# A hybrid attention and convolution layer on eight cores: two steps of K's third block in the ramp, K's later blocks, weights, evictions and index key in another order

### Which function is being tuned?

```python
def reference(x, norm_pre_g, w_in, conv_w, w_out, norm_post_g):
    xn = rms_norm(x, norm_pre_g)                      # x: 1024 x 1024, float32
    (h, b_gate, c_gate, z_conv, q, k, v, z_attn,
     q_idx, k_idx, w_idx) = split(xn @ w_in)          # 8 parts of 512, then 256, 64, 4
    y_conv = b_gate * causal_conv3(c_gate * h) * silu(z_conv)
    q, k, q_idx, k_idx = rope_partial(...)            # first 16 of 64 dims of each head
    score = sum_h w_idx[h] * relu(q_idx[h] . k_idx)   # 4 index heads, chunk-causal
    sel = top_k(score, 256)                           # 256 keys for each query
    o = softmax(q . k[sel] / 8) @ v[sel]              # 8 heads of 64
    y = concat(y_conv, o * silu(z_attn)) @ w_out
    return x + rms_norm(y, norm_post_g)
```

### What does the change do?

K's third block of columns gets its first two steps of the contraction (k = 0 and 1) in the ramp; for that the first 256 columns of the third weight unit, laid out by column block, are loaded (128 KB) and split ahead of the second block of x. The second and third blocks of x are rounded in halves, the second is also loaded in halves, and the matmuls on the rounded part no longer wait for the rest of x. K's fourth unit is loaded before the last four row tiles, the rest of block three is computed ahead of block four, with the index logits between, and three of Q's units between block four's halves; Q's last unit goes into V. The index query is evicted without the norm, whose square goes into the index weights. The index key's copy stands between the two roundings of its query's weights. GpSimd takes over four small tables, part of the index key's rest and the second copy of the index query. In the search the jobs stand at other steps (V's last two tiles both in the last), the scaling of h stands one operation later, and the attention's lists of steps are changed.

```diff
-K_UNITS = (0, 1, 2, 6)
+K_UNITS = (0, 1, 2, 3)
 Q_BLOCK, H_BLOCK, C_BLOCK, ZA_BLOCK, ZC_BLOCK, B_BLOCK = range(6)
 BLOCK_COL = {"q": 4 * DC, "h": 0, "c": 2 * DC, "zc": 3 * DC, "b": DC, "za": 7 * DC}
-Q_UNITS = (3, 4, 5, 7)
-V_UNITS = tuple(range(8, 12))
+Q_UNITS = (4, 5, 6, 8)
+V_UNITS = (7, 9, 10, 11)
...
+EARLY = slice(0, 2 * P)
+SECOND_PARTS = (slice(2 * P, HALF), slice(HALF, 2 * HALF))
...
-W5.0 W5.1 S3 O3 W5.2 T4 W5.3 T5 Y O4 F0 F1 T6 O5 F2 T7 F3 O6 F4 O7 F5 G0 G1 G2""")
-
-
-
-
-ACT_STEPS = steps("""h21 h22 h23 h24 e0 e1 h25 t0 e2 ta e3 t1 g0 g1 o0 h28 t2 o1 e4 g2 h29 tc e5 t3 g3 o2 h30 h31 h32 h33 o3 e6 g4 g5
-t4 e7 h34 t5 h35 o4 g6 h36 t6 h37 o5 g7 h38 t7 h39 o6 o7""")
-
-
-
-
-DVE_STEPS = steps("""u m0 m1 m2 p0 m3 r0 r1 ga p1 o0 r2 m4 p2 r3 o1 m5 gz p3 r4 o2 r5 m6 o3 m7 p4 gb r6 yq p5 o4 p6 r7 o5 p7 o6 o7""")
+W5.0 W5.1 T4 S3 O3 W5.2 W5.3 T5 Y O4 F0 F1 T6 O5 F2 T7 F3 O6 F4 O7 F5 G0 G1 G2""")
...
+ACT_STEPS = steps("""h21 h22 h23 h24 e0 e1 h25 t0 e2 ta e3 t1 g0 g1 o0 h28 h29 h30 t2 o1 e4 g2 h31 tc e5 t3 g3 o2 h32 t4 h33 h34 o3 e6 g4 g5
+e7 t5 h35 o4 h36 g6 t6 h37 o5 g7 h38 t7 h39 o6 o7""")
...
+DVE_STEPS = steps("""u m0 m1 m2 p0 m3 r0 r1 ga p1 o0 r2 m4 p2 r3 o1 y1 m5 gz p3 r4 o2 r5 p4 m6 m7 o3 y3 gb yq p5 r6 o4 p6 r7 o5 y5 p7 o6 o7 y7""")
...
-TASKS = {3: ["P"], 7: ["R4", "R5"], 8: ["R6", "R7"], 10: ["B"], 17: ["Q", "V0"], 18: ["V1"], 19: ["V2"], 21: ["V3"],
-         24: ["V4"], 27: ["V5"], 28: ["H20"], 30: ["V6"], 31: ["V7"]}
+TASKS = {2: ["H7"], 3: ["H8"], 4: ["R4", "R5"], 5: ["H9"], 6: ["H10"], 7: ["R6", "R7"], 9: ["P", "H11"], 12: ["B"], 18: ["Q", "V0"], 19: ["V1"], 20: ["V2"], 22: ["V3"],
+         25: ["V4"], 28: ["V5"], 29: ["H20"], 31: ["V6", "V7"]}
...
-                sp.dma_start(first_b[:], t_in["first_b"]).then_inc(first_loaded[1], 16)
+                sp.dma_start(first_b[:, X_B], t_in["first_b"][:, X_B]).then_inc(first_loaded[1], 16)
+                sp.dma_start(unit_raw(K_UNITS[2])[:, EARLY], t_in["units"][K_UNITS[2]][:, EARLY]).then_inc(early_loaded, 16)
+                sp.dma_start(first_b[:, X_B.stop:], t_in["first_b"][:, X_B.stop:]).then_inc(first_loaded[2], 16)
...
-                load_unit(2)
+                sp.dma_start(unit_raw(2)[:, EARLY.stop:], t_in["units"][2][:, EARLY.stop:]).then_inc(unit_loaded[2], 16)
...
+                load_unit(3)
                 for t in range(4, TILES):
                     load_rows(t)
 
                 sp.wait_ge(S["ki_sum"], 2)
                 sp.dma_start(ks[0:RH, :], kk[RH:ROT, :]).then_inc(S["ki_swapped"], 16)
                 sp.dma_start(ks[RH:ROT, :], kk[0:RH, :]).then_inc(S["ki_swapped"], 16)
-                load_unit(3)
...
+                for n in (7, 8, 9, 10):
+                    load_unit(n)
                 gather_k(0)
+                load_unit(11)
                 gather_k(1)
-                load_unit(8)
-                load_unit(7)
-                load_unit(9)
-                load_unit(10)
                 for a, table in enumerate((rotC, rotS)):
                     sp.dma_start(table[ROT:P, :], t_in["rot"][a][ROT:P, :]).then_inc(S["tables_loaded"], 16)
-                load_unit(11)
...
-            pool.wait_ge(S["ki_rope"], 3)
-            for n in range(2):
-                cols = slice(n * HALF, (n + 1) * HALF)
-                g.tensor_scalar(kiH[0:HD, cols], kk[0:HD, cols], 1.0, None, ALU.mult).then_inc(S["ki_hi"], 1)
-
-            pool.wait_ge(S["ki_lo"], 2)
-            for n in range(3, 10):
-                split_unit(n)
-            for n in (10, 11):
-                pool.wait_ge(*unit_arrived(n))
-                g.tensor_scalar(unit_hi(n), unit_raw(n), 1.0, None, ALU.mult).then_inc(S["v_w_hi"], 1)
+            g.tensor_tensor(unit_lo(2)[:, a], unit_raw(2)[:, a], unit_hi(2)[:, a].bitcast(F32), ALU.subtract).then_inc(S["k2_lo"], 1)
+            pool.wait_ge(*unit_is_hi(2))
+            g.tensor_tensor(unit_lo(2)[:, b], unit_raw(2)[:, b], unit_hi(2)[:, b].bitcast(F32), ALU.subtract).then_inc(S["w_lo"], 1)
+            split_unit(3)
+
+            pool.wait_ge(S["w_lo"], 4)
+            pool.wait_ge(S["qi_hi"], 1)
+            g.tensor_scalar(qiH[HD:P, :, :], qiH[0:HD, :, :].bitcast(F32), 1.0, None, ALU.mult).then_inc(S["qi_hi"], 1)
+            halo = rstd[:, TILES - 2:TILES - 1]
+            pool.wait_ge(S["qi_hi"], 2)
+            pool.wait_ge(S["rstd_ready"], 1)
+            g.tensor_scalar(wI[:], w_raw[:], own, own, ALU.mult, ALU.mult).then_inc(S["wI_ready"], 1)
+            g.tensor_scalar(half_rstd[:], own, 0.5, None, ALU.mult)
+            g.tensor_scalar(half_rstd2[:], own, 0.5, own, ALU.mult, ALU.mult)
+            g.tensor_scalar(r2_diag[:, HALO:OWN], ident[:], own, own, ALU.mult, ALU.mult).then_inc(S["r2_built"], 1)
+            g.tensor_scalar(r2_diag[:, 0:HALO], ident[:, P - HALO:P], halo, halo, ALU.mult, ALU.mult).then_inc(S["r2_built"], 1)
+            pool.wait_ge(S["r2_built"], 2)
+            pool.wait_ge(S["ki_hi"], 2)
+            g.tensor_tensor(kiH[HD:P, HALF:SEQ], kk[0:HD, HALF:SEQ], kiH[0:HD, HALF:SEQ].bitcast(F32), ALU.subtract).then_inc(S["ki_rest"], 1)
+            pool.wait_ge(S["ki_rest"], 1)
+
+            for n in range(4, 12):
...
+            k_second(0, 2)
+
+            for k in range(1, HALVES):
+
+                if k == 1:
+                    pe.wait_ge(S["wi_lo"], 2)
+                    pe.wait_ge(S["first_lo"], 2)
+                if k == 2:
+                    pe.wait_ge(*unit_is_split(0))
                 for n in range(2):
-                    pe.wait_ge(S["x_lo"], 2 * k + n + 1 if k < 2 else k + 3)
                     cols = slice(n * HALF, (n + 1) * HALF)
-                    mm(pb[n], wi2[:, k, :], xh[:, k, cols], start=False, stop=False)
-                    i = mm(pb[n], wi2[:, k, :], xl[:, k, cols], start=False, stop=(k == KB - 1))
+                    at = [k_columns(0, cb, k) for cb in range(2)]
+                    pe.wait_ge(S["x_hi"], 2 * k + n + 1)
+                    mm(ki_bank(n), wi2[:, k, :], xh[:, k, cols], start=False, stop=False)
+                    for cb in range(2):
+                        mm(k_bank(cb, n), unit_hi(0)[:, at[cb]], xh[:, k, cols], start=False, stop=False)
+                    for cb in range(2):
+                        mm(k_bank(cb, n), unit_lo(0)[:, at[cb]], xh[:, k, cols], start=False, stop=False)
+                    pe.wait_ge(S["x_lo"], 2 * k + n + 1)
+                    mm(ki_bank(n), wi2[:, k, :], xl[:, k, cols], start=False, stop=False)
+                    for cb in range(2):
+                        mm(k_bank(cb, n), unit_hi(0)[:, at[cb]], xl[:, k, cols], start=False, stop=False)
+                if k == 1:
+                    k_second(1, 2)
...
+            k_second(2, 2)
+            k_second(3, 2, (0,))
             pe.wait_ge(S["iq_rope"], 6)
             for h in range(IH):
                 i = nc.tensor.transpose(pb[2][:, h * P:(h + 1) * P], iq[:, h * HD:h * HD + P], ident[:])
             i.then_inc(S["qiT_psum"], 1)
-            k_second(0, 3)
-            k_second(1, 3)
-
-            pe.wait_ge(S["ki_lo"], 2)
+            k_second(3, 2, (1,))
+            k_second(4, 2)
+            k_second(5, 2, (0,))
+            norm_rows(0)
+            k_second(5, 2, (1,))
+            norm_rows(1)
+            k_second(6, 2, (0,))
+
+            pe.wait_ge(S["ki_lo"], 1)
             pe.wait_ge(S["qi_hi"], 2)
             pe.wait_ge(S["qi_lo"], 2)
+            logits(0)
+            k_second(6, 2, (1,))
+            k_second(7, 2, (0,))
+            pe.wait_ge(S["ki_rest"], 1)
+            for j in (1, 2):
+                pe.wait_ge(S["k_raw"], j)
+                logits(j)
+            logits(3)
+            k_second(7, 2, (1,))
+            logits(4)
+            k_second(0, 3, (0,))
+            logits(5)
+            logits(6)
+            k_second(0, 3, (1,))
+            logits(7)
+            for k in (1, 2, 3):
+                k_second(k, 3)
...
+                if n == 0:
+                    own_unit(Q_BLOCK, 3, 7)
+                if n == 1:
+                    pe.wait_ge(S["q_ready"], 1)
+                    pe.wait_ge(S["r2_built"], 2)
+                    mm(pb[7][:, 0:OWN], ones[:], r2_diag[:], start=True, stop=True).then_inc(S["r2_psum"], 1)
...
+            act.wait_ge(early_loaded, 16)
+            A(unit_hi(2)[:, EARLY], unit_raw(2)[:, EARLY], ACT.Copy).then_inc(S["early_hi"], 1)
+            act.wait_ge(first_loaded[2], 16)
             round_ki(1)
             round_first(1)
-            act.wait_ge(x_loaded[1], 16)
             for n in range(2):
+                act.wait_ge(x1_loaded[n], 16)
...
+            round_iq(0)
             for n in range(2):
                 act.wait_ge(S["ki_psum"], n + 1)
-                A(ks[0:HD, half[n]], pb[n][HD:P, :], ACT.Copy).then_inc(S["ki_tmp"], 1)
+                A(ks[0:HD, half[n]], ki_bank(n)[HD:P, :], ACT.Copy).then_inc(S["ki_tmp"], 1)
+            round_iq(1)
+            round_unit(2)
+            round_unit(3)
             square_rows(4)
```

(123 more changed lines are left out.)

130 lines of the change are left out of this document (57 added, 73 removed).

### What does the profiler show before the change?

The page is one execution under the profiler, slowest core; times in us unless marked ns, Lnnn a source line. Parts: engine busy times, 40 slices in busy tenths (PEclk is TensorE's granted clock), DMA queues, the critical chain, the costliest instruction groups (busy, mean ns, idle before and its releaser), DMA issues.

```text
span 191.7 us, 2851 instructions; the slowest of 8 cores (189.5 to 191.7 us)
## 1 busy us (share of the span) xinstructions
PE 180.7 (94%) x968; PEld 150.5 (79%) x968; DVE 132.7 (69%) x334; ACT 122.3 (64%) x218; POOL 116.7 (61%) x67
## 2 busy tenths in 40 slices
PE   6986999999999999999999999999999999889980
PEld 6854888898777888888888888999688677679970
DVE  0526921748986676998689999998485866886353
ACT  4449585984893736445464668784767689877560
POOL 1022200506559798984904999942999848999910
PEclk9999999999999999999999999999999999999999
DMA  7899999969736946947246269953857567387002
GB/s 179 204 289 345 335 328 291 359 188 250 233 67 222 286 121 189 269 68 162 84 71 172 92 190 307 281 209 113 254 210 245 173 202 228 118 195 245 1 0 109
DMA packets 13438, 37.78 MB, mean 197 GB/s; under 512 B 2144, under 2 KB 4320, under 8 KB 13424
## 3 DMA queue, kind: packets, MB, share of 16 engines
q1 hardware_dynamic: 13280, 37.34, 65.1%
q10 hardware_dynamic: 144, 0.26, 0.4%
HBM read 34.39 MB, written 0.52 MB: 182 GB/s over the span
## 4 chain that ended last, share of the span: by engine, by line
PE 83%; DMA 6%; POOL 2%; DVE 2%; ACT 2%; issue 1%; SPq 1%; DVEq 0%; ACTq 0%
PE banks L593 19%; PE banks L594 19%; PE banks L595 19%; PE banks L687 7%; DMA xraw<-xT 6%; PE banks L865 4%; PE banks L850 4%; PE banks L839 3%; POOL wlo L515 2%; PE banks L676 2%; PE banks L634 2%; PE banks L635 1%; PE banks L723 1%; PE banks L724 1%; DVE xl L1089 1%
## 5 line engine op out<-in xcount | busy, mean ns | idle before, releaser
L515 POOL TENSOR_TENSOR wlo<-wraw,whi 128x1024 fp32r<-128x1024 f32 x25 | 59.5, 2401 | 21.8 <-ACT whi L908 13.4
L593 PE MATMUL banks<-whi,xh 128*128 128x512 f32 x72 | 28.2, 392 | 0.0
L595 PE MATMUL banks<-whi,xl 128*128 128x512 f32 x72 | 28.0, 390 | 0.0
L594 PE MATMUL banks<-wlo,xh 128*128 128x512 f32 x72 | 28.0, 389 | 0.0
L908 ACT ACTIVATE whi<-wraw 128x1024 fp32r<-128x1024 f32 x23 | 23.7, 1053 | 6.5 <-DMA wraw<-units 6.3
L593 PE MATMUL banks<-xh,whi 128*128 128x512 f32 x60 | 23.7, 394 | 0.1
L594 PE MATMUL banks<-xl,whi 128*128 128x512 f32 x60 | 23.4, 390 | 0.0
L595 PE MATMUL banks<-xh,wlo 128*128 128x512 f32 x60 | 23.4, 390 | 0.0
L1006 ACT ACTIVATE junk_low<-key,cand 128x512 bf16<-128x512 f32 x16 | 11.6, 723 | 11.1 <-DVE cand L1250 7.8
L1006 ACT ACTIVATE junk_high<-key,cand 128x512 bf16<-128x512 int16 x16 | 11.5, 722 | 10.3 <-DVE cand L1250 10.3
L595 PEld LDWEIGHTS banks<-whi,xl 128*128 128x128 f32 x72 | 13.5, 188 | 2.9
(11 more groups left out here) (225 smaller groups left out, 444.7 us busy)
## 6 DMA issues: line engine op xcount, KB each, us to landing
wraw<-units SPq DMA_DIRECT2D x30, 512.0 KB, 4.8
rows<-x_rows SPq DMA_DIRECT2D x8, 512.0 KB, 16.9
xraw<-xT SPq DMA_DIRECT2D x7, 512.0 KB, 12.9
more_raw<-units SPq DMA_DIRECT2D x5, 512.0 KB, 4.6
whi_raw<-units SPq DMA_DIRECT2D x4, 512.0 KB, 6.0
iqraw<-w_iq SPq DMA_DIRECT2D x2, 520.0 KB, 21.5
adm<-admit SPq DMA_DIRECT2D x2, 512.0 KB, 5.8
xg<-own_T SPq DMA_DIRECT2D x1, 520.0 KB, 6.1
```

What stands on the lines that cost most here:

```text
L515: g.tensor_tensor(unit_lo(n), unit_raw(n), unit_hi(n).bitcast(F32), ALU.subtract).then_inc(S["w_lo"], 1)
L593: mm(acc, lh, rh, start=first, stop=False)
L594: mm(acc, lh, rl_, start=False, stop=False)
L595: return mm(acc, ll, rh, start=False, stop=last)
```

### How long did it take before?

| | before |
|---|---|
| time, median of 3 runs | 193.7 us (193.45 to 193.87) |
| the profiled execution, span of its slowest core | 191.7 us |
| spans of the eight cores | 189.5 to 191.7 us |
| PE busy | 180.7 us (94%) |
| DVE busy | 132.7 us (69%) |
| ACT busy | 122.3 us (64%) |
| POOL busy | 116.7 us (61%) |
| read from HBM | 34.39 MB |
| share of PE in the chain that ended last | 83% |

### What was expected?

The prediction took the kernel to be bound by TensorE almost everywhere. It summed 193.7 - 2.3 (ramp) - 0.5 (attention) = 190.9 us, with a range of 189.0 to 193.5 us.

### Did it help?

About level: a run takes 0.47% less time than it did.

| | before | after |
|---|---|---|
| time, median of 19 runs each | 193.7 us | 192.84 us |
| ratio of the runs, 95% interval | | 0.9953 (0.9936 to 0.9969) |
| profiled execution, slowest core | 191.7 us | 190.1 us |
| spans of its eight cores | 189.5 to 191.7 us | 188.3 to 190.1 us |
| PE busy | 180.7 us (94%) | 181.0 us (95%) |

The kernel became faster by 0.47%, 0.9 us. Forecast were 190.9 us, 2.8 us less, with a range from 189.0 us up that holds the result; the size was off by a factor of three. In some executions the cores of one die, or of both, run at a lower granted clock and the time is 210 us or more; ratios, times behind them and mean spans leave these out, and where a trace is one of them, a core of the undisturbed die is shown. First the page of the kernel after: its span, busy time, and the chain that ended last.

The account below looks back on a forecast made before the run.

Parts of the forecast that it names:

- TensorE bounds the kernel, and only its waits can be won: Whole kernel: TensorE nine tenths busy or more from 20 to 175 us but for small gaps; gains only where it waits.
- The ramp, 2.3 us: Between 10 and 20 us: two k steps of K's third block move into gaps of some 2.4 us, saving 2.3 us.
- the 0.4 us that the bytes alone gave: In the ramp: the extra 128 KB ahead of x cost about 0.4 us of transfer at 300 to 330 GB/s.
- The lead survives the middle: Between ramp and attention: solid matmul work in either order, the search's spare time and earlier start together covering the lead.
- The search has 1 us to spare and starts earlier: At the search's end: VectorE idles 0.90 us before the first masking, so about 1 us to spare; the search starts earlier.
- three reasons for an earlier search: Search: same count of K steps before index logits, 1.4 us of tables to GpSimd, 0.69 us of h's scaling off the chain.
- The attention, 0.5 us: Between 150 and 170 us: TensorE idles 1.3 us; separated products and earlier fourth transposes may return 0.5 us.
- The other side: a later norm, roundings in the search's early steps: Strongest case for slower: norm set back 1.6 us, roundings delay ScalarE's counts in the search; 194.5 us, chance of slower 0.10.
- five waits of 1 us: In the search's early steps: roundings ahead of ScalarE's counts wait for transfers, five times 1 us, less the spare time.

### Why was the prediction wrong in size?

The direction and the bound were right, the size was not: 2.8 us were forecast, 0.9 us measured. The main cause is a step of the prediction that missed: that the work between the ramp and the attention is solid in either order. It is not. The two steps of K's third block that moved into the ramp were among the matmuls behind which the index query's rotation had been hidden: 6.4 us of TensorE work stood there before, 2.1 us stand there now. TensorE now waits 1.27 to 1.92 us on every core (0.25 us in the mean before), and gives back what the ramp had won. With the two steps put back in front of the rotation's consumer this wait was 0 on all eight cores and the ramp's idle time was back at 1.27 us (mean). The measured gain is made in the attention: with its lists of before alone put back the time was 194.0 us.

Point by point:

- **TensorE bounds the kernel, and only its waits can be won.** Held: the difference is made in its idle time.
- **The ramp, 2.3 us.** Mis-sized. It was read from the slowest core, which waited for 2.5 us in the ramp. The mean of the eight cores was 1.20 us, and 0.97 us of it went; from slowest to slowest core it was 1.5 us. Besides, x comes later than the 0.4 us that the bytes alone gave: the rounding of its second block starts 0.8 us later (8.9 to 9.6 us, means of the cores), that of its third 2.1 us later (11.7 to 13.8 us). Between 5 and 10 us the cores' transfers ran at 248 GB/s in the mean in place of 280 GB/s. How much of that is the extra transfer and how much the splitting was not tried.
- **The lead survives the middle.** The step that failed. The prediction called the work between the ramp and the attention solid in either order. What stretches the rotation is GpSimd: its split of a weight unit runs for 2.4 us, and a VectorE operation on 128x32 numbers with both inputs in SBUF, 0.18 us alone, takes 0.45 to 1.89 us and ends just behind the split. An estimate from the eight cores: at 0.18 us it would leave a mean wait of 0.44 us in place of 1.38 us. The rest is ScalarE, which evicted the query 0.65 to 2.11 us late on six cores, behind its squares of the rows; the core with the longest wait is one of these, and its first operation took only 0.45 us. With the rotation's inputs and products held in PSUM (which also drops a wait inside it, worth 0.4 us: 0.77 us for 1.17 us), TensorE's idle time between 38 and 60 us fell from 1.38 us to 0.05 us (means) in one trace, where the eviction was on time on all cores, and to 0.50 us in another, where it was late on some; the time fell from 192.8 to 191.9 us (ratio to the kernel before 0.9911, 0.9876 to 0.9945), the mean span of the cores from 189.3 to 188.0 us, and the attention began 1.3 us earlier in the first trace. The Trainium skill has the rule in "SBUF — State Buffer", section "SBUF: two separate sides": VectorE and GpSimd share a pair of ports under an exclusive lock, and whichever of a VectorE operation with two SBUF inputs and a GpSimd operation that reads SBUF starts first keeps it for the whole instruction. The traces agree: on all eight cores the short operation ends 0.04 to 0.06 us behind the long one. One and a half more matmul steps put ahead of the transposes, with the collision left in, brought 0.7 us in the mean span and little in the time (ratio 0.9942): about half of the wait moved on, mostly to the first logits.
- **The ramp's steps were worth about nothing as changed.** With them taken out again the mean span of the cores, over all timed runs, was 189.5 us against 189.3 us; the median time went from 192.8 to 193.5 us, with intervals that overlap (0.9936 to 0.9969, and 0.9949 to 1.0025). With the rotation held in PSUM the same steps were worth 0.8 us (0.9911 against 0.9954, whose intervals overlap too), and 1.5 us in the mean span (188.0 against 189.5 us, where no runs overlap).
- **The search has 1 us to spare and starts earlier.** Held, barely. Its last two wide operations took 2.96 and 2.77 us in place of 1.27 and 1.22 us, by the same collision, since GpSimd is later than before and no longer idle there. The bias was complete at 133.6 us on the slowest core, 132.8 us before, and TensorE lost 0.09 us by it. The forecast had not seen the collision, though the spare time covered it; one core of the kernel before already had it (2.47 and 3.27 us for these two operations). Of the three reasons for an earlier search one failed: the 0.69 us of h's scaling did not leave the chain behind the scan, but only changed places with the wide operation before the bias, from 129.69 to 130.17 us. And since the first matmul of the scores waits for that scaling, a late search can now hold TensorE back there: with the ramp's steps taken out two cores lost 1.54 and 0.89 us between 130 and 150 us, where the scan took 4.34 us for 2.29 us beside GpSimd's split. What the move of the scaling alone costs was not tried. The search's first count came 0.6 us earlier (63.8 to 63.2 us, means).
- **The attention, 0.5 us.** Mis-sized, and this is where the gain is made: idle time between 150 and 170 us went from 1.34 to 0.08 us on every core. With the attention's lists of before put back into the changed kernel the time was 194.0 us (ratio 1.0021, 0.9991 to 1.0051) and both waits, 0.7 and 0.6 us, were back.
- **The other side: a later norm, roundings in the search's early steps.** The later norm came and was mis-sized, but cost little: its root starts at 46.9 us in place of 41.7 us (means), 5.2 us later where 1.6 us were priced, and TensorE did not wait for it in the changed kernel. The roundings cost nothing that shows. (The sum of this side is off as well: five waits of 1 us, less the stated 1 us to spare, make 194.9 us and not 194.5 us.) From the search's first count to the bias it took 68.4 us before and 68.8 us after (means), of which the collision at its end alone explains more than the difference.
- **One core for eight.** The mean span fell by 1.4 us (190.7 to 189.3 us over all timed runs), the slowest core's by 1.0 us (191.5 to 190.5 us): the cores lie further apart (standard deviation 0.6 us before, 0.8 us after). The forecast had no term for that. A long stand in the ramp costs more than itself: with the ramp's steps taken out and the rotation in PSUM one core stood for 3.23 us, its clock was 0.64 of full in the 5 us around the end of the stand, and it ended last, at 192.4 us; with the steps taken out alone a core that stood for 2.25 us had 0.66 there. Whether that is what spreads the cores of the changed kernel was not isolated, and none of its profiled cores shows a ramp wait over 0.93 us.

The sum as measured, mean of the cores of the two traces: 1.0 us won in the ramp, 1.1 us lost at the transposes, 1.3 us won in the attention; these make 1.2 of the 1.7 us by which the mean span fell there. The rest is not accounted for by idle time between matmuls, and its cause stays open.

### What carries over to other kernels?

Before work is moved into a gap, ask what it was hiding where it stood: the chain that it covered there can become visible, here as a wait of 1.38 us. Size a gap by all cores, not by the slowest one. Where a short VectorE operation on the critical chain can meet a long GpSimd one, keep one of its inputs in PSUM, or let it run outside the long one.

### What did the runs show of the hardware?

- VectorE with two SBUF inputs against GpSimd: 128x32 numbers 0.18 us alone, 0.45 to 1.89 us behind a running 2.4 us split; with one input in PSUM 0.17 us during the same split. A scan of 128x1024 numbers took 2.29 us, and 4.34 us where it began 0.6 us into such a split. Both sides pay: GpSimd's difference of 128x1024 numbers took 3.35 and 4.07 us for 2.40 us when VectorE's wide operations came between.
- A VectorE operation with a single SBUF input (64x512, float32, into SBUF) was stretched as well, 1.33 us for 0.42 us, when it met the split.
- After TensorE had stood for 3.23 us in the ramp the granted clock was 0.64 between 10 and 15 us and 0.68 between 15 and 20 us: in part of each stretch it was at 1.2 GHz, in the rest at 2.4 GHz. After a stand of 2.25 us in another variant it was 0.66 in the first of these stretches and 1.00 in the second. After single stands of 0.93 to 1.59 us it stayed at 1.00.
